# Second layer's experts: every expert multiplied with all latents, instead of 16 gathered rows per head and token

## The chip, the cores and the metric

The kernel runs on one core of one Trainium2 chip. The time is the device time of one execution in microseconds, and less is better. The core has five engines that run side by side and wait for each other through semaphores: TensorE (PE, matrix products; the trace lists its weight loads apart as PEld), VectorE (DVE), ScalarE (ACT), GpSimd (POOL) and SyncE (SP, which here only issues transfers). Transfers run on 16 DMA engines. Working memory is SBUF (128 partitions); TensorE writes to PSUM, eight banks of 128 partitions x 512 fp32 values.

## The reference, cut to what matters

Two layers run over 256 context tokens and 256 latent tokens of width 1024. Each layer is a token mixer (attention) and then a PEER expert mixer. In the second layer only the latents need an expert mixer, since only they are returned. Per token and head (8 heads), product keys choose 16 of 128 x 128 = 16384 experts; each chosen expert is one row of `u` (a dot product with the token, then GELU) and one row of `v` (added with weight gate x activation):

```
s1 = einsum('thd,hkd->thk', q[:, :, 0], sub_k1);  v1, i1 = top_k(s1, 16)
s2 = einsum('thd,hkd->thk', q[:, :, 1], sub_k2);  v2, i2 = top_k(s2, 16)
cand = v1[..., :, None] + v2[..., None, :]        # 256 candidates
top_s, top_pos = top_k(cand, 16)
expert_idx = i1 * 128 + i2 at top_pos;  gates = softmax(top_s)
a = gelu(einsum('td,thkd->thk', t, u_tab[expert_idx]))
out = einsum('thk,thkd->td', gates * a, v_tab[expert_idx])
```

Then the result is scaled by an adaLN gate, added to the stream, and the last RMSNorm with gain `norm_out` gives the output. Everything is fp32.

## The kernel before, in words

Tokens are worked in four chunks of 128 (two context, two latent). Up to about 230 us adaLN rows, norms and the first mixer run. From then on the kernel goes through units: a unit is one head of one chunk, 16 slots. `ORDER = (0, 1, 2, 3, 2, 3)` gives 48 units: 32 of the first layer, then 16 of the second layer for the latent chunks (2 and 3). For each slot GpSimd issues one indirect DMA (`indirect_dma_start`, line 712) that gathers for each of the 128 tokens the 8 KB row `u|v` of its expert, 1 MB in all, into one of up to 16 ring places of `arena`. VectorE takes the dot product of the `u` half with the token (`dots`, line 2244), ScalarE makes GELU (1624) and diagonal matrices of gate times activation (1606, 1631), and TensorE adds the `v` halves into PSUM through 64 x 64 diagonal products (`combine`, line 1369). `ring_places` and `usable` fix by hand which place each slot takes; a gather waits until the earlier holder of the place has been used (`slots_free`). VectorE chooses the experts of unit n + 2 while unit n is summed (`tops_now`, `choose`, lines 2164 to 2201), from scores of TensorE (`queries` 773, `score` 781), whose query weights SyncE loads head by head (`job`).

At `n == FIRST` (unit 32) each engine runs `second_layer()`: the grouped-query attention of the second layer. It has two halves of eight heads (chunk 2, then chunk 3; `g_attention(0)`, `g_attention(H)`), with queries and keys from `query_rows` and `last_rows` (1160), scores (1181), transposes (1189), values (1200) and output products (1211 and, at the end, `late_out`, 1234). Into the second half the kernel before weaves the first unit of chunk 2 (query jobs for 128 columns, scores, choices, its four groups of combining), and the units of the second layer follow. Work that must sit at a given position is put into the stream of units by hand: each engine's generator `lat()` yields position numbers, and `Turns` runs the next piece when that position is due. The semaphores count up through the whole program, so where a unit or job vanishes, the counts behind it change with it.

The matrix products named here have fp32 operands. `queries` shows the shape that comes back in the change:

```
for k in range(KD):
    last = nc.tensor.matmul(Q_BANK[:, side * 256 + at:side * 256 + at + width], weights[:, k, :], hT_at(k, lo, width),
                            start=(k == 0), stop=(k == KD - 1))
```

with KD = 8; `hT` holds the normed tokens turned (width on the partitions). At the end `out_rows` norms the two latent chunks and SyncE stores them; chunk 2 is stored while the units of chunk 3 run.

Of the kernel before, what the change touches and what calls it, by code (L numbers as in the profile page):

```python
# [2 lines left out]

# [5 lines left out]
ALU = mybir.AluOpType  # L9
# [3 lines left out]
P = 128  # L13
# [7 lines left out]
H = 8  # L21
# [22 lines left out]
ORDER = (0, 1, 2, 3, 2, 3)  # L44
UNITS = H * len(ORDER)
SLOTS = UNITS * TOPK
GATE_AT, FFN_AT = (8 * TOPK - 4, 20 * TOPK, 40 * TOPK - 4), 11 * TOPK + 4
# [5 lines left out]
LAST = (FIRST - 1, UNITS - 1)  # L53
LAST_BANKS = (6, 7)

# [15 lines left out]
class Turns:  # L71
# [6 lines left out]
    def run(self, position):  # L78
        while self.due is not None and self.due <= position:
            self.due = next(self.program, None)  # L80


class Kernel:
# [23 lines left out]
    def build(self):  # L107
        nc = self.nc
        with ExitStack() as ctx:
# [7 lines left out]
            self.hT_lat_flat = turned[:, KD * CTX:]  # L117
# [42 lines left out]
    def places(self):  # L160
# [63 lines left out]
        self.out_gain = self.x[:, 0, :]  # L224
        self.psq, self.pvar, self.pstd, self.prstd = (v(S, 576 + 32 * i, 8, 4) for i in range(4))
# [17 lines left out]
    def ring_places(self):  # L243

        self.place, self.freed_by, self.turn, holder = [], [], [], {}
        start = (9, 6, 0, 1, 10, 11, 7, 8) * 2 + (9, 6, 0, 1, 2, 3, 4, 5, 12, 13, 14)
        first = (6, 0, 1, 2, 3, 5, 4, 6, 0, 1, 2, 11)
        for n in range(SLOTS):
            if n < len(first):
                pos = first[n]  # L250
            elif FIRST * TOPK <= n < FIRST * TOPK + len(start):
                pos = start[n - FIRST * TOPK]
            else:
                pos = min(self.usable(n), key=lambda p: (holder.get(p, -1), p))
# [5 lines left out]
    def usable(self, n):  # L260
# [4 lines left out]
        return range(10 if n < FIRST * TOPK // 2 - 8 else 12 if n < FIRST * TOPK else 15)  # L265
# [5 lines left out]
    def trunk(self):  # L271
# [95 lines left out]
        out_ready, out_stored = sem("out_ready"), sem("out_stored")  # L367

# [61 lines left out]
        def chunk_of(n):  # L430
            return ORDER[n // H]

# [38 lines left out]
        with nc.Block() as block:  # L471
            @block.sync
            def _(sp):
# [125 lines left out]
                sp.wait_ge(raw_done, 2)  # L599
                sp.dma_start(next1[1], self.w_query_tiles(1, 3)).then_inc(next_loaded, 16)  # L600
                job(2 * H)
                sp.wait_ge(idx_ready, idx_count(FIRST - 1))
                sp.dma_start(keys_next, self.keys_of_job(1, 1)).then_inc(next_loaded, 16)
# [5 lines left out]
                sp.wait_ge(raw_done, 7)  # L609
                sp.dma_start(next1[0], self.w_query_tiles(1, 2)).then_inc(next_loaded, 16)  # L610
                sp.wait_ge(gy_done, H)
                sp.dma_start(self.wq_third[0], self.w_query_tiles(1, 4)).then_inc(w_q_loaded[0], 16)
                sp.wait_ge(ptr_done, 8)
                sp.dma_start(self.wq_third[1], self.w_query_tiles(1, 5)).then_inc(w_q_loaded[1], 16)
                sp.dma_start(self.keys_third, self.keys_of_job(1, 2)).then_inc(w_q_loaded[1], 16)
                for j in range(THIRD + 1, 3 * H):
                    job(j)
                sp.wait_ge(added, NC + CC)
                sp.wait_ge(rows_spread, 5)
                sp.dma_start(self.out_gain[0:1], d["norm_out"]).then_inc(line_landed, 16)  # L620
                sp.wait_ge(later_done, 2)
                sp.dma_start(self.gate_f[0:1], self.mod_line(1, LAT, G_F)).then_inc(line_landed, 16)
                for ready, (i, at, width) in enumerate(((0, 0, D), (1, 0, D // 2), (1, D // 2, D // 2))):
                    sp.wait_ge(out_ready, ready + 1)
                    sp.dma_start(self.out[0, i * P:(i + 1) * P, at:at + width], h[:, (CC + i) * D + at:(CC + i) * D + at + width]).then_inc(out_stored, 16)
                sp.wait_ge(out_stored, 48)

            @block.gpsimd
            def _(pool):
# [35 lines left out]
                for n in range(SLOTS):  # L665
# [7 lines left out]
                    if n == GATE_AT[2]:  # L673
                        spread(self.out_gain, 7)
                        spread(self.gate_f, 7)
# [2001 lines left out]
```

## Time and profile before

| | |
|---|---|
| median of 3 runs | 2354.15 us (2352.92 to 2356.31) |
| profiled execution: its time from first to last instruction (span) | 2354.6 us; the profile has no other time for it |
| TensorE busy / VectorE / ScalarE / GpSimd | 1642.6 / 1551.2 / 857.3 / 947.4 us |
| moved by DMA | 925.82 MB, mean 393 GB/s |
| chain that ended last: DMA / TensorE / VectorE | 45% / 27% / 15% |
| first layer's last gathered row used | about 1573 us |
| mixer of the second layer | about 1577 to 1731 us |

A busy share is the part of the span in which an engine has an instruction of its own running; TensorE's instructions are pipelined, so its durations overlap, and the distance from one start to the next tells what one costs. The chain of waits goes back from the last instruction to what released each step. The granted clock is given as a share of TensorE's full 2.4 GHz; its two levels are 1.2 and 2.4 GHz, and a number between them is a mean over time.

### The profile page before, as it was taken

The page shows a single profiled execution, that of the slowest core. Times are in us where ns is not written, and L with a number is a line of the kernel's source. Part 1 is how long each engine was busy: PE and PEld are TensorE (multiplying, and loading weights), DVE is VectorE, ACT ScalarE, POOL GpSimd, SP SyncE. Part 2 cuts the span into 40 slices and gives each one's busy share as a digit, 9 for nine tenths or more (in the row PEclk, how much of TensorE's full clock was granted, in tenths as well). Part 3 has the DMA queues.
Part 4 walks back from the last instruction along what each step waited for, and adds up shares of the span by engine and source line. Part 5 has one row for each costly group of instructions (what it writes and reads, how often), then busy time and mean ns, then how long its engine had stood idle before and what let it go on. Part 6 is the DMA issues. An engine that isn't in the chain of part 4 may idle for free.

```text
span 2354.6 us, 27362 instructions
## 1 busy us (share of the span) xinstructions
PE 1642.6 (70%) x9173; PEld 719.8 (31%) x9173; DVE 1551.2 (66%) x3640; ACT 857.3 (36%) x2552; POOL 947.4 (40%) x840
## 2 busy tenths in 40 slices
PE   7997887768777666868555655679787755555566
PEld 3644543323333222323111111125454311111111
DVE  1226676887766667877767665545767877766654
ACT  2223444436443333444423523233433333332322
POOL 1112343544454444544444444420243645444441
PEclk9998998988988788888787877689998887778768
DMA  9997899999999999999999999983699999999996
GB/s 399 377 371 293 336 397 419 421 421 411 421 421 419 420 419 420 419 420 420 420 418 408 420 422 421 421 342 134 241 388 412 420 421 421 421 422 421 421 421 289
DMA packets 140202, 925.82 MB, mean 393 GB/s; under 512 B 17031, under 2 KB 23975, under 8 KB 33310
## 3 DMA queue, kind: packets, MB, share of 16 engines
q0 software_dynamic: 112816, 807.16, 83.1%
q1 hardware_dynamic: 27102, 116.91, 12.4%
q8 instruction: 72, 1.18, 0.2%
q14 instruction: 68, 0.56, 0.1%
q10 hardware_dynamic: 144, 0.01, 0.0%
HBM read 922.87 MB, written 1.15 MB: 392 GB/s over the span
## 4 chain that ended last, share of the span: by engine, by line
DMA 45%; PE 27%; DVE 15%; issue 5%; ACT 4%; POOL 3%; SPq 0%; POOLq 0%; DVEq 0%; ACTq 0%
DMA arena<-in_uv,small 43%; PE bank L1369 11%; DVE arena L2244 8%; PE bank L773 3%; POOL arena L712 3%; PE bank L738 2%; ACT aux L1631 2%; PE bank L153 1%; PE bank L1160 1%; PE bank L920 1%; PE bank L1097 1%; PE bank L759 1%; DMA arena<-in_ada 1%; DVE aux L2166 1%; PE bank L750 1%
## 5 line engine op out<-in xcount | busy, mean ns | idle before, releaser
L712 POOL DMA_INDIRECT arena<-in_uv,small x764 | 900.9, 1179 | 1202.6 <-PE bank L1369 875.7
L1369 PE MATMUL bank<-arena,aux 64*64 64x512 f32 x5888 | 930.3, 780 | 637.7 <-ACT aux L1631 602.1
L2244 DVE CUSTOM_DVE_ANT_0 arena<-arena,h 128x1024 f32<-128x1024 f32 x764 | 920.9, 1226 | 481.2 <-DMA arena<-in_uv,small 458.6
L1369 PEld LDWEIGHTS bank<-arena,aux 64*64 64x64 f32 x5888 | 264.8, 174 | 1248.2 <-ACT aux L1631 713.5
L1624 ACT ACTIVATE small<-small 128x4 f32<-128x4 f32 (+2 forms) x208 | 43.0, 207 | 1144.7 <-DVE small L2244 1136.6
L1631 ACT ACTIVATE aux<-aux,small 128x64 f32<-128x64 f32 x768 | 207.3, 339 | 7.0 <-ACT small L1624 0.3
L1606 ACT ACTIVATE aux<-small 128x64 f32<-128x64 f32 x768 | 205.7, 339 | 11.3 <-issue 2.6
L773 PE MATMUL bank<-hT,aux 128*128 128x256 f32 (+1 forms) x752 | 163.9, 374 | 5.3 <-DMA aux<-in_w_query 2.5
L773 PEld LDWEIGHTS bank<-hT,aux 128*128 128x128 f32 x752 | 133.9, 196 | 49.4 <-issue 27.8
L1578 ACT ACT_TABLE_LOAD x67 | 86.0, 1283 | 1.2
L2244 DVE DVE_READ_ACCUMULATOR2_ANT small<- 128x1 f32 x768 | 63.4, 83 | 0.0
L148 POOL DMA_DIRECT2D mod_rows<-aux x24 | 12.4, 523 | 120.8 <-DVE aux L2031 71.0
L1595 ACT ACT_TABLE_LOAD x47 | 60.3, 1283 | 0.8
L153 PE MATMUL bank<-arena,aux 128*32 128x512 f32 x288 | 40.5, 675 | 15.1 <-DMA arena<-in_ada 8.4
L2164 DVE MAX8 aux<-bank 128x8 f32<-128x128 f32 x84 | 25.0, 298 | 35.5 <-PE bank L781 25.7
L738 PE MATMUL bank<-arena,hT 128*128 128x384 f32 x128 | 45.4, 515 | 4.1 <-ACT hT L1475 3.0
L759 PE MATMUL bank<-arena 128*128 128x256 f32 x192 | 44.8, 383 | 0.9 <-ACT h L1712 0.9
L759 PEld LDWEIGHTS bank<-arena 128*128 128x128 f32 x192 | 35.8, 190 | 11.7 <-issue 4.5
L2108 DVE TENSOR_TENSOR aux<-bank,aux 128x256 f32<-128x256 f32 x16 | 6.8, 425 | 48.3 <-ACT aux L1499 39.9
L2193 DVE TENSOR_TENSOR aux<-small 128x512 f32<-128x512 uint32 x46 | 31.8, 691 | 2.9
L2195 DVE TENSOR_TENSOR aux<-aux,small 128x512 f32<-128x512 f32 x46 | 31.8, 692 | 1.6
L738 PEld LDWEIGHTS bank<-arena,hT 128*128 128x128 f32 x128 | 25.6, 202 | 23.4 <-ACT hT L1475 4.2
(278 smaller groups left out, 1626.3 us busy)
## 6 DMA issues: line engine op xcount, KB each, us to landing
arena<-in_ada SPq DMA_DIRECT2D x36, 1024.0 KB, 9.9
aux<-in_w_query SPq DMA_DIRECT2D x43, 512.0 KB, 9.3
arena<-in_uv,small POOLq DMA_INDIRECT x764
arena<-in_w_head SPq DMA_DIRECT2D x16, 512.0 KB, 10.3
hT<-in_ada SPq DMA_DIRECT2D x7, 1024.0 KB, 8.5
arena<-in_w_qkv SPq DMA_DIRECT2D x3, 2048.0 KB, 8.5
h<-in_ada SPq DMA_DIRECT2D x5, 1024.0 KB, 12.9
arena<-in_w_o SPq DMA_DIRECT2D x4, 1024.0 KB, 10.0
```

The source lines that it names most:

```text
L153: last = self.nc.tensor.matmul(bank[s * Q:(s + 1) * Q, :], cs[:, k, :], weights[:, 2 * s:2 * s + 2, :], start=(k == 0), stop=(k == KD - 1))
L712: nc.gpsimd.indirect_dma_start(out=slot_at(pos), out_offset=None, in_=d["uv"][unit // FIRST], in_offset=bass.IndirectOffsetOnAxis(ap=self. ...
L738: last = nc.tensor.matmul(b[:, 0:HALF], hT_at(k, c * P, P), self.w_in[half][:, k, :], start=(k == 0), stop=(k == KD - 1))
L759: last = nc.tensor.matmul(b[:, half * 256:half * 256 + 256], wq_head[:, k, half * P:half * P + P], cT[:, k, at:at + 256], start=(k == 0), ...
L773: last = nc.tensor.matmul(Q_BANK[:, side * 256 + at:side * 256 + at + width], weights[:, k, :], hT_at(k, lo, width), start=(k == 0), stop= ...
L1369: last = nc.tensor.matmul(bank[2 * r + m][out:out + 64, :], self.dg[rr, (s + o) % 8, :], slot_at(at)[rr, cols], start=first, stop=False)
L1578: nc.scalar.activation(self.warm, self.iota[:, 0:1], ACT.Gelu).then_inc(warmed, 1)
L1595: nc.scalar.activation(self.gate[:, m % 4, :], self.top, ACT.Exp, bias=self.nb, accum_out=self.es).then_inc(gate_done, 1)
L1606: last = nc.scalar.mul(self.gid[:, k, :], self.ident2, self.gate[:, m % 4, g * GRP + k:g * GRP + k + 1])
L1624: nc.scalar.activation(self.w[:, n % 2, ks], self.a[:, n % 2, ks], ACT.Gelu).then_inc(gelu_done, 1)
L1631: nc.scalar.mul(self.dg[:, s % 8, :], self.gid[:, k % GRP, :], self.w[:, n % 2, k:k + 1]).then_inc(diag_ready, 1)
L2244: last = nc.vector.tensor_tensor_reduce(out=slot_at(at)[:, 0:D], in0=slot_at(at)[:, 0:D], in1=h[:, c * D:(c + 1) * D], scale=1.0, scalar=0 ...
```

## The change

The units of the second layer go: `ORDER` becomes `(0, 1, 2, 3)`, and with it go the gathers, dot products, diagonals and combining of 256 slots, the work woven into the second half's attention, and `out_rows`. `second_layer()` keeps the mixer alone, and runs after all units. A new `dense_layer()` follows on each engine, in three stages.

Stage 1, hidden values. The host lays `u` out in 128 blocks (`ut`): block b holds the 128 experts of first index b, turned. TensorE multiplies each block with all 256 latents (8 products of 128x128 by 256 columns), two blocks to a PSUM bank, four banks in turn; ScalarE writes GELU of a pair into `hidden` (`arena`), `hidden[i2, i1, token]`. SyncE streams the blocks in order, 512 KB each, into four buffers in `h`. Every ten blocks (`PERIOD`) one head's queries and scores come between; VectorE does the top-16 and picks `i1`, `i2` and the scores of the chosen 16 (`pick`), then all softmax weights at once (`share`). TensorE turns indices and weights (`flip_picks`, `flip_shares`), so that each token has a column of 128 (head, choice) entries.

Stage 2, gates. For each token two one-hot matrices of 128 entries x 128 are made from an index row: of the second index (GpSimd, all four tokens of a batch), and of the first index times the weight (VectorE for two tokens, ScalarE for two by Abs and Relu). Their product on TensorE is the token's 128 x 128 gate matrix in PSUM. 64 batches of four tokens; VectorE multiplies the gates into `hidden` in place.

Stage 3, values. For each of 128 blocks of `v` (512 KB, plain rows) TensorE adds `hidden[:, b, tokens]` x block into four PSUM banks (2 chunks x 2 halves of the width), 4 products of 128x128 by 512 columns. The last four blocks are summed bank by bank. Then gate, residual, norm and stores, by halves of 512 columns.

```diff
-ORDER = (0, 1, 2, 3, 2, 3)
+ORDER = (0, 1, 2, 3)
+STREAM = 4
+BATCH = 4
+BATCHES = CTX // BATCH
+PERIOD, SCORE_AT = 10, 4
+PICKS_AT, GATES_AT, EXP_AT = 96, 104, 47
+TAIL = STREAM
...
+        self.hidden = v(A, 0, NKEY, CTX)
+        self.stream = [hc[:, i * D:i * D + D] for i in range(STREAM)]
...
@@ SyncE
+                sp.wait_ge(ft_done, 2 * (NC + CC))
+                for i in range(2 * NKEY):
+                    if i >= STREAM:
+                        sp.wait_ge(block_used.sem, block_used.at(i - STREAM + 1))
+                    src = d["ut"][i] if i < NKEY else d["v1"][(i - NKEY) * P:(i - NKEY + 1) * P, :]
+                    sp.dma_start(self.stream[i % STREAM], src).then_inc(stream_loaded[i % STREAM].sem, 16)
+                    if i % PERIOD == PERIOD - 1 and i // PERIOD + 1 < H:
+                        dense_job(i // PERIOD + 1)
...
@@ GpSimd
+                for q in range(BATCHES):
+                    if q >= STREAM:
+                        pool.wait_ge(spread_done.sem, spread_done.at(q - STREAM + 1))
+                    for j, t in hot_tokens(q):
+                        last = nc.gpsimd.tensor_scalar(self.hot[q % STREAM][:, 0, j, :], self.iota_row, self.slot_rows[:, 1, t:t + 1], None, ALU.is_equal)
+                    last.then_inc(second_hot.sem, 1)
...
@@ TensorE
-                    g_attention(H, {0: next_score, 2: lambda: turned_transposes(7), 4: first_group, 5: tops_taken, 7: second_group})
-                    late_out(0, 3, 5)
-                    combine(FIRST, 2)
-                    late_out(0, 5, H)
+                    g_attention(H, {2: lambda: turned_transposes(7)})
+                    late_out(0)
                     late_out(1)
-                    combine(FIRST, 3)
...
+                def hidden_block(b):
+                    pe.wait_ge(stream_loaded[b % STREAM].sem, stream_loaded[b % STREAM].at(stream_turn(b)))
+                    if b >= 8 and b % 2 == 0:
+                        pe.wait_ge(hidden_done.sem, hidden_done.at(b // 2 - 3))
+                    out = bank[b // 2 % 4][:, b % 2 * CTX:b % 2 * CTX + CTX]
+                    for k in range(KD):
+                        last = nc.tensor.matmul(out, self.stream[b % STREAM][:, k * P:(k + 1) * P], hT_at(k, CTX, CTX), start=(k == 0), stop=(k == KD - 1))
+                    last.then_inc(block_used.sem, 1)
...
+                def spread_batch(q):
+                    pe.wait_ge(second_hot.sem, second_hot.at(q + 1))
+                    pe.wait_ge(first_hot.sem, first_hot.at(q + 1))
+                    pe.wait_ge(last_hot.sem, last_hot.at(q + 1))
+                    pe.wait_ge(gated.sem, gated.at(q - 3)) if q >= 4 else pe.wait_ge(hidden_done.sem, hidden_done.at(NKEY // 2 - 3 + q))
+                    for j in range(BATCH):
+                        last = nc.tensor.matmul(bank[q % 4][:, j * P:(j + 1) * P], self.hot[q % STREAM][:, 0, j, :], self.hot[q % STREAM][:, 1, j, :], start=True, stop=True)
+                    last.then_inc(spread_done.sem, 1)
...
+                def value_product(b, ci, n):
+                    return nc.tensor.matmul(sum_bank(ci, n)[:], self.hidden[:, b, ci * P:(ci + 1) * P], self.stream[b % STREAM][:, 512 * n:512 * n + 512],
+                                            start=(b == 0), stop=(b == NKEY - 1))
...
@@ ScalarE
+                        nc.scalar.activation(self.arena[:, 2 * m * CTX:2 * (m + 1) * CTX], bank[m % 4][:], ACT.Gelu).then_inc(hidden_done.sem, 1)
...
+                        hot = self.hot[q % STREAM][:, 1]
+                        for j, t in hot_tokens(q)[2:]:
+                            last = nc.scalar.activation(hot[:, j, :], self.iota_row, ACT.Abs, bias=self.slot_rows[:, 3, t:t + 1])
+                        last.then_inc(far_done.sem, 1)
+                        act.wait_ge(far_done.sem, far_done.at(q + 1))
+                        for j, t in hot_tokens(q)[2:]:
+                            last = nc.scalar.activation(hot[:, j, :], hot[:, j, :], ACT.Relu, bias=self.slot_rows[:, 2, t:t + 1], scale=self.slot_rows[:, 4, t:t + 1])
+                        last.then_inc(last_hot.sem, 1)
...
@@ VectorE
+                def near_hot(q):
+                    for j, t in hot_tokens(q)[:2]:
+                        last = nc.vector.tensor_scalar(self.hot[q % STREAM][:, 1, j, :], self.iota_row, self.slot_rows[:, 0, t:t + 1],
+                                                       self.slot_rows[:, 2, t:t + 1], ALU.is_equal, ALU.mult)
+                    last.then_inc(first_hot.sem, 1)
...
+                def gate_hidden(q):
+                    dve.wait_ge(spread_done.sem, spread_done.at(q + 1))
+                    part = self.hidden[:, :, q * BATCH:(q + 1) * BATCH].rearrange("p i t -> p t i")
+                    nc.vector.tensor_tensor(part, part, bank[q % 4][:].rearrange("p (t i) -> p t i", t=BATCH), ALU.mult).then_inc(gated.sem, 1)
```

## Rows read from the trace of the kernel before

**Rows 1.** The page: engines' busy time; GB/s in 40 slices of the span.
```profile
PE 1642.6 (70%) x9173; PEld 719.8 (31%) x9173; DVE 1551.2 (66%) x3640; ACT 857.3 (36%) x2552; POOL 947.4 (40%) x840
...
GB/s 399 377 371 293 336 397 419 421 421 411 421 421 419 420 419 420 419 420 420 420 418 408 420 422 421 421 342 134 241 388 412 420 421 421 421 422 421 421 421 289
```

**Rows 2.** Windows: busy of PE, PEld, DVE, ACT, POOL; PEclk, DMA share, GB/s.
```profile
100.00:160.00 60.00, 59.20 (x320) 35.63 (x312) 16.60 (x39) 15.01 (x45) 9.85 (x19) 1.00 0.94 375
...
1577.00:1663.00 86.00, 79.65 (x343) 48.27 (x340) 44.87 (x127) 30.08 (x98) 2.72 (x3) 1.00 0.39 144
...
1860.00:2323.00 463.00, 258.65 (x1516) 78.54 (x1520) 313.64 (x684) 151.09 (x486) 218.43 (x185) 0.77 1.01 421
```

**Rows 3.** The chain in the second layer's units: start us, us, what.
```profile
2146.18 24.18 DMA arena<-in_uv,small
2172.54 3.60 PE bank L1369 x16
```

**Rows 4.** A query side (chain, groups by form), 512-column products, a head's scores.
```profile
327.73 3.65 PE bank L773 x16
...
L773 PE MATMUL bank<-hT,aux 128*128 128x256 f32 x624 | 145.8, 388 | 2.5 <-DMA aux<-in_w_query 2.5
...
1636.63 6.88 PE bank L1160 x16
...
1744.29 1.09 PE bank L781 x8
```

**Rows 5.** The chain from the mixer's second half to the query products.
```profile
1646.14 3.85 PE bank L773 x32
...
1658.53 3.59 PE bank L773 x32
...
1723.98 3.60 PE bank L1369 x32
...
1731.84 8.86 PE bank L773 x32
```

**Rows 6.** VectorE's instructions in time: two heads' maxima in the first half.
```profile
1603.82 0.69 DVE L2362 TENSOR_REDUCE small<-bank 128x1 f32<-128x512 f32 x1
...
1606.21 0.68 DVE L2362 TENSOR_REDUCE small<-bank 128x1 f32<-128x512 f32 x1
```

**Rows 7.** Groups by form, VectorE and ScalarE: count, busy us and mean ns.
```profile
L2147 DVE TENSOR_TENSOR bank<-bank,arena 128x512 f32<-128x512 f32 x8 | 5.6, 696 | 0.3
...
L2120 DVE TENSOR_TENSOR h<-h,small 128x1024 f32<-128x1024 f32 x8 | 9.8, 1225 | 0.3
L2344 DVE TENSOR_TENSOR aux<-aux,h 128x128 f32<-128x128 f32 x16 | 4.7, 292 | 0.5
...
L1631 ACT ACTIVATE aux<-aux,small 128x64 f32<-128x64 f32 x768 | 207.3, 339 | 7.0 <-ACT small L1624 0.3
L1475 ACT ACTIVATE hT<-bank,small 128x128 f32<-128x128 f32 x24 | 8.7, 459 | 14.1 <-DVE small L2084 14.1
```

**Rows 8.** Groups by form, GpSimd: the ones that are no transfer.
```profile
L659 POOL PARTITION_BROADCAST arena<-arena x6 | 9.8, 1683 | 0.1
...
L630 POOL IOTA small<- 128x16 int32 x1 | 0.1, 141 | 9.9 <-issue 9.9
```

**Rows 9.** VectorE in time: two top-16 and a choice, first and last instruction.
```profile
1747.59 0.30 DVE L2164 MAX8 aux<-bank 128x8 f32<-128x128 f32 x1 [6.31 <-ACT arena L1562]
...
1757.19 0.17 DVE L2198 SCALAR_TENSOR_TENSOR small<-small 128x16 int32<-128x16 f32 x1
```

**Rows 10.** DMA issues: count, KB each, median us from issue to landing.
```profile
aux<-in_w_query SPq DMA_DIRECT2D x43, 512.0 KB, 9.3
...
arena<-in_w_query SPq DMA_DIRECT2D x1, 512.0 KB, 3.4
```

**Rows 11.** The chain's last products and the tail.
```profile
2336.87 7.97 PE bank L1332 x36
...
2349.22 0.75 DVE h L2395
```

More of the change, by code:

```diff
@@ L80, in run, with at @@
             self.due = next(self.program, None)
+@dataclass(frozen=True)
+class Again:
+    sem: object
+    base: int
+    def at(self, count):
+        return self.base + count
 class Kernel:
@@ L623, in _ @@
[L623 to L626, printed above, removed]
+                sp.wait_ge(slots_free, FIRST * TOPK // 2)
+                sp.dma_start(self.iota_row, d["iota"]).then_inc(iota_loaded.sem, 16)
@@ L628, in _ @@
+                for ci in range(CC):
+                    for m in range(2):
+                        sp.wait_ge(out_ready, 2 * ci + m + 1)
+                        sp.dma_start(self.out[0, ci * P:(ci + 1) * P, 512 * m:512 * m + 512], self.last_rows[ci][:, 512 * m:512 * m + 512]).then_inc(out_stored, 16)
+                sp.wait_ge(out_stored, 64)
             @block.gpsimd
@@ new lines, in flip_picks, with flip_shares @@
+                def flip_picks():
+                    pe.wait_ge(picked.sem, picked.at(1))
+                    for side in range(2):
+                        for ci in range(CC):
+                            last = nc.tensor.transpose(bank[6][:, side * CTX + ci * P:side * CTX + ci * P + P], self.picks[:, ci, side, :], ident[:])
+                    last.then_inc(flipped.sem, 1)
+                def flip_shares():
+                    pe.wait_ge(weighed.sem, weighed.at(1))
+                    for ci in range(CC):
+                        last = nc.tensor.transpose(bank[7][:, ci * P:ci * P + P], self.shares[:, ci, :], ident[:])
+                    last.then_inc(flipped.sem, 1)
@@ new lines, in share @@
+                def share():
+                    best = self.best.rearrange("p c (h k) -> p (c h) k", h=H)
+                    part = self.shares.rearrange("p c (h k) -> p (c h) k", h=H)
+                    shape = [P, CC * H, TOPK]
+                    link(nc.vector.tensor_tensor(part, best, best[:, :, 0:1].broadcast_to(shape), ALU.subtract))
+                    dve.sem_inc(shifted.sem, 1)
+                    dve.wait_ge(shares_done.sem, shares_done.at(1))
+                    link(nc.vector.tensor_reduce(self.share_sum, part, AX.X, ALU.add))
+                    link(nc.vector.reciprocal(self.share_inv, self.share_sum))
+                    link(nc.vector.tensor_tensor(part, part, self.share_inv.unsqueeze(2).broadcast_to(shape), ALU.mult))
+                    dve.sem_inc(weighed.sem, 1)
```

387 lines of the change are left out of this document (188 added, 199 removed).

## The prediction

> **What bounds the kernel now.** I read the engine table first, then the slices, then stages, then the chain of waits. No engine is full: TensorE is busy 70% of the span, and outside one dip the DMA engines move 420 GB/s [rows 1]. By stages: from 1860 to 2323 us, some eleven units (16 gathers each) of the second layer's experts, the DMA share is 1.01 at 421 GB/s while TensorE is busy 259 of 463 us [rows 2]. The chain says the same: 24.2 us of waiting for gathered rows, then 3.6 us of TensorE, again and again [rows 3]. So the second layer's experts run at the speed of the gathers: 256 of 1 MB each (128 rows of 8 KB), 1.05 MB / 421 GB/s = 2.49 us each, 637 us in all. They start inside the mixer; from its end, where the query products of both latent chunks start (1731.8 us [rows 5]), to the last product (2344.8 [rows 11]) it is 613 us. The change takes this bound away; what matters is what TensorE then costs.
>
> **The price of a TensorE instruction.** The trace records each fp32 product twice: the query product of one side is 8 instructions in the code (KD = 8), and the rows count 16 for it. Of 256 columns there are 6 + 8 + 6 heads of two sides, 40, one of them with its weights in another tile; 39 x 16 is the 624 of the form row [rows 4]. Reading a record as an instruction would halve everything below. So: one side, 8 instructions 128x128 by 256 columns, 3.65 us in the chain at x16; 8 instructions by 512 columns, 6.88 us, 0.86 us each; the four score products of a head 1.09 us [rows 4]. The clock granted in the dense stretches is 1.00, the 2.4 GHz level (100 to 160 us, 1577 to 1663), against 0.77 where TensorE is busy little more than half [rows 2]. Two sides in a row take 8.86 us at the low clock behind a pause and one side 3.65 at the high one [rows 4, 5]; the 128-column job of 32 records, at 3.59, has 0.112 us a record. 16 records at the pace of the 512-column ones would be 3.44. I take 3.60, with 3.50 and 3.70 as ends.
>
> **Part 1, nothing before 1577 us moves.** The first layer's order, gathers and products stay, and its last gathers and the loads behind them end as before.
>
> **Part 2, the mixer gets shorter.** Out of its way go two 128-column query jobs (3.85 and 3.59 us [rows 5]), a score each, four groups of combining (3.60 us each, one is the row at 1723.98), and on VectorE the top-16, choices and dots. The second half's attention can start near 1655.7 instead of 1662.1 us (3.85 + 3.59, less about 1.0 that the last turned query then waits for VectorE). Its pace is then VectorE's, maximum to maximum 2.39 us [rows 6]: 8 heads 19.1, the query rotation among them about 3, the last head's transposes and values about 2.5, so 1680.5; then 16 output products at 0.86 = 13.8, to 1694.3; from the last of them to the turned rows 7.9 us as before (1723.98 to 1731.84, the combining there hid in it). The dense part starts at about 1702, 30 us earlier than the row of 1731.84. Bounds 1697 and 1712.
>
> **Part 3, every expert's hidden value.** 128 blocks of 8 products by 256 columns, the same shape as a query side, and 16 query sides: 144 x 3.60 = 518.4 us. Eight heads' scores 8 x 1.09 = 8.7, six transposes about 0.7. Sum 528 (bounds 144 x 3.50 and 144 x 3.70: 513 and 543), to 2230. Beside it: GELU of 128x512 for each pair of blocks is about 0.7 us on ScalarE every 7.2 us. VectorE does per head and chunk two top-16 and one pick, 1747.59 to 1757.4 = 9.8 us [rows 9], 19.6 us a head against ten blocks and two sides, 43 us: hidden, all heads done near block 80, before the transposes at 96. The table stream is 512 KB per block: 1.25 us at 421 GB/s against 3.6. A quiet 512 KB load landed in 3.4 us, the median in the crowded queue was 9.3 [rows 10]; SyncE issues block i when block i-4 has been used, three blocks = 10.8 us ahead, so both ends fit. The weights' jobs sit in the same SyncE queue, but each waits for a product that is then already past (query and keys of a head are used by block 10h+4, the job is issued after block 10h+9). The first blocks are issued at the last transposes, 1.8 us before the dense part, and block 0 is wanted after a 3.6 us query side. No stall, cost nothing; without this cover the first would cost 2 us.
>
> **Part 4, gates laid out and multiplied in.** 64 batches of four latents. Per batch TensorE has four 128-column products, 0.9 to 1.1 us (as the scores). VectorE: one 128x512 product from PSUM, 0.70 [rows 7], and two 128x128 compares at 0.29 (the two-input form) or a little less: 1.25 us. ScalarE: two Abs with a pointer bias and two Relu with pointer scale and bias; a 128x64 with a pointer is 0.339, a 128x128 with two is 0.459 [rows 7]. Back to back each costs less, the 768 of the 64-column form are busy 207 us, 0.27 each: I take 0.32 and 0.41, and with the wait between the pairs 1.6 us. GpSimd: four 128x128 compares, which no row shows. Below I bound one by the IOTA of 16 columns, 0.141, above by a 1024-column broadcast, 1.68 [rows 8]; I take 0.4 to 0.45, nearer the low end by its size, 1.7 us a batch. Rings of four batches decouple the engines, so the slowest sets the pace: ScalarE and GpSimd together make 1.8 us, 64 x 1.8 = 115, plus 4 us for handing over at both ends (last GELU, first one-hot, last product and multiplication). 119 us, to 2349. Bounds: VectorE's 1.25 gives 84; GpSimd at 1.68 per compare gives 6.7 a batch, 430.
>
> The multiplication walks `hidden` at a step of 1 KB. No row has such a step; the lower bound is the 0.70 us above, the upper the 1024-element form, 1.23 [rows 7], for twice the time per element: VectorE 1.8 us a batch, just at my pace. The Trainium skill, SBUF — State Buffer, section on Door 1, says that accesses crossing to a new 16-byte line pay a penalty. By it every element of this walk is such a crossing, and the sum would be mine to some 10 us more, no row here shows which; without the rule it stays.
>
> The Trainium skill, GPSIMD Engine Reference, section 3.1, gives about 2.6 cycles per element for two-input elementwise work, and a dispatch on top; for 128 elements at its 1.2 GHz that is an estimate of 0.28 us plus dispatch for one compare, 1.1 us and more for four. No run here shows it; the sum would go down to ScalarE's 1.6, 106 us.
>
> **Part 5, the value products.** 128 blocks of four products by 512 columns: 512 x 0.86 = 440 us. Stream per block 1.25 against 3.44; the first four blocks load during part 4. To 2789.
>
> **Part 6, the tail.** After the last product: multiply and add of the last half 1.3 (VectorE is some 2.8 us behind with the first chunk), squares, root and reciprocal 1.5, two scaled halves 1.4, store about 4: 11 us. Before, from the last product at 2344.8 to the end it was 9.8 [rows 11].
>
> **Sum.** 1702 + 528 + 119 + 440 + 11 = 2800 us of span. The profiled span before, 2354.6, is the median 2354.15 within 0.02%, so no correction. Behind the mixer's end stood 623 us before (1731.8 to 2354.6) and stand 1098 after; less the 30 that the mixer gives back that is 445 us more, 19% slower.
>
> **Rivals.**
> - *GpSimd sets part 4.* For: the compare is unseen, VectorE's compares share the stage. Against: the small IOTA takes 0.14 us [rows 8]. At 1.0 us per compare a batch is 4 us: 260 instead of 119, 2940. Chance 0.12.
> - *The clock does not hold.* For: the dense rows are 60 and 86 us long, these stretches 530 and 440. Against: 1.00 in both dense windows [rows 2]. At a mean of 0.90: 968 / 0.9 = 1076, 2910. Chance 0.07.
> - *The stream starves TensorE.* Decides when a load takes over 10.8 us from its issue. At 14 us a block cycle is (14 + 3.6) / 4 = 4.4: 256 x 0.85 = 218 more, 3020. Against: gathers are gone, the queue carries a third of its rate. Chance 0.04.
> - *The other side: an instruction is one record.* If a block of 8 products by 256 columns cost 1.8 us and a value block 1.72, parts 3 and 5 would be 268 and 220, the sum 2320, faster by 1.5%. It decides from a block price below 1.9 us. Against: 624 records for 39 sides [rows 4]. Chance 0.02.
> - Main forecast, parts 3 and 5 at 3.6 and 3.44 us a block, part 4 at 1.25 to 2.3 us a batch: 0.75.
>
> **Numbers.** The likeliest is 2800. Its own bounds: low 1697 + 513 + 84 + 438 + 10 = 2742; high 1712 + 543 + 151 (2.3 a batch) + 445 + 12 = 2863. The range reaches into the first two rivals: 2750 to 2880. A change of 0.2% either way could not be told from none; slower by more than that 0.975, within 0.005, faster 0.02.
>
> **What would show it.** TensorE busy near 100% with clock 1.00 for two stretches, 528 us and 440 us, DMA share near 0.35 in the first and 0.37 in the second; 16 records per 3.6 us; a first hidden block near 1706; 64 batches in 115 us with ScalarE or GpSimd without gaps; no wait of TensorE for the stream. Wrong if a block costs far from 3.6 us, if part 4 lasts over 150 us, or if the mixer ends after 1712.

## The result, and the profile after

The median is 2818.05 us (2816.26 to 2824.05, four runs) against 2354.84 us in four runs of the kernel before: ratio 1.197 [1.195, 1.199]. The forecast was 2800. The profiled execution of after has a span of 2822.3 us and is the longest of the four, some 6 us above the median; stages below are read from it.

The page of after: busy time of the engines, the granted clock and GB/s in 40 slices, and the two table streams (count, KB each, median us to landing).

```profile
PE 2307.2 (82%) x10635; PEld 1300.3 (46%) x10635; DVE 1352.5 (48%) x3258; ACT 783.4 (28%) x2200; POOL 789.3 (28%) x838
...
PEclk9989888988878789778776999999999868999999
...
GB/s 404 377 319 321 393 419 421 409 422 418 420 420 420 420 420 419 421 421 413 421 421 421 240 1 121 158 139 161 144 149 152 94 1 60 152 153 154 151 156 112
...
h<-in_ut SPq DMA_DIRECT2D x128, 512.0 KB, 3.6
h<-in_v SPq DMA_DIRECT2D x128, 512.0 KB, 3.6
```

Against [rows 1], the GB/s row falls in the last 16 slices from about 420 to about 150 (and to about nothing in stage 2): the tables are read at a third of the speed at which the gathered rows came. TensorE's busy time grew by 665 us. Windows of after, one in each dense stage (same columns as [rows 2]):

```profile
1750.00:1850.00 100.00, 100.00 (x473) 88.25 (x472) 39.85 (x138) 8.33 (x14) 0.00 (x0) 1.00 0.45 147
2250.00:2350.00 100.00, 72.65 (x344) 62.38 (x344) 80.00 (x129) 66.74 (x172) 100.00 (x172) 0.70 0.00 1
2450.00:2550.00 100.00, 100.00 (x234) 44.27 (x233) 0.00 (x0) 0.00 (x0) 0.00 (x0) 1.00 0.50 152
```

In stages 1 and 3 TensorE is full at clock 1.00 and the DMA engines are half idle. In stage 2 it is GpSimd that is full, and TensorE runs at a mean clock of 0.70. Where [rows 3] had a wait for gathered rows and 3.6 us of TensorE in turn, the chain is now TensorE alone, but for the gates and one load near the end. Groups by form from 1690 us on (count, busy us, mean ns, idle before):

```profile
L1316 PE MATMUL bank<-hT,h 128*128 128x256 f32 x2048 | 446.3, 379 | 0.0
L1346 PE MATMUL bank<-h,arena 128*128 128x512 f32 x1024 | 442.6, 595 | 5.1 <-DMA h<-in_v 3.8 <-DVE arena L2523 1.4
...
L2523 DVE TENSOR_TENSOR arena<-arena,bank 128x512 f32<-128x512 f32 x64 | 82.9, 1295 | 110.8 <-PE bank L1341 110.6
...
L759 POOL TENSOR_SCALAR hT<-aux 128x128 f32<-128x128 f32 x128 | 75.2, 610 | 0.0
...
L2008 ACT ACTIVATE hT<-hT,aux 128x128 f32<-128x128 f32 x64 | 28.2, 487 | 1.1
...
L2004 ACT ACTIVATE x<-aux 128x128 f32<-128x128 f32 x64 | 22.1, 392 | 19.8 <-PE bank L1341 19.8
...
L2515 DVE TENSOR_SCALAR x<-aux 128x128 f32<-128x128 f32 x64 | 21.4, 386 | 0.2 <-DVE aux L2509 0.2
```

128 blocks of 8 products left 2048 records, 128 blocks of 4 left 1024: two records an instruction, as was read from [rows 4]. The chain of after, mixer to first blocks (answers to [rows 5]):

```profile
1649.55 1.09 PE bank L1190 x4
1650.64 9.43 PE bank L1182 x16
...
1711.66 6.38 PE bank L819 x16
1718.04 3.45 PE bank L1316 x16
```

L1182 is the product of [rows 4] that took 6.88 us there, L819 the query side (L773 before). The chain of after in stage 2:

```profile
2224.01 4.66 POOL x L759 x8
2228.67 4.63 POOL hT L759 x8
2233.30 4.64 POOL x L759 x8
```

Eight compares are two batches: 2.32 us a batch, all of it GpSimd's. The chain of after at the end (answers to [rows 11]):

```profile
2789.65 3.88 PE bank L1346 x9
...
2793.54 3.59 DMA h<-in_v
...
2797.27 16.60 PE bank L1346 x32
```

Before the load the value products cost 0.431 us a record (3.88 / 9), behind it 0.519 (16.60 / 32); the granted clock from 2797 to 2814 us is 0.84.

Term by term, us:

| term | predicted | measured | difference |
|---|---|---|---|
| dense part starts | 1702 | 1711.7 | +9.7 |
| stage 1, hidden values | 528 | 508.0 | -20.0 |
| stage 2, gates | 119 | 147.8 | +28.8 |
| stage 3, values | 440 | 446.4 | +6.4 |
| tail | 11 | 8.4 | -2.6 |
| span | 2800 | 2822.3 | +22.3 |

### The profile page after: what moved, and what is told of

Read it like the earlier page. It is cut to its first block, busy times and chain, and to the rows that moved or that the text cites. A ratio compares the mean times of both kernels' runs of the same rounds, so it can differ in the third digit from the quotient of the medians.

```text
span 2822.3 us, 29565 instructions
## 1 busy us (share of the span) xinstructions
PE 2307.2 (82%) x10635; PEld 1300.3 (46%) x10635; DVE 1352.5 (48%) x3258; ACT 783.4 (28%) x2200; POOL 789.3 (28%) x838
## 4 chain that ended last, share of the span: by engine, by line
PE 54%; DMA 26%; POOL 7%; DVE 7%; issue 4%; ACT 3%; SPq 0%; POOLq 0%; DVEq 0%; ACTq 0%
DMA arena<-in_uv,small 24%; PE bank L1346 16%; PE bank L1316 16%; PE bank L1452 7%; PE bank L819 4%; DVE arena L2304 3%; POOL hT L759 2%; POOL x L759 2%; POOL arena L750 2%; PE bank L784 2%; PE bank L172 1%; ACT aux L1690 1%; PE bank L805 1%; PE bank L942 1%; PE bank L1119 1%
## 5 line engine op out<-in xcount | busy, mean ns | idle before, releaser
L1452 PE MATMUL bank<-arena,aux 64*64 64x512 f32 x3936 | 628.7, 784 | 395.2 <-ACT aux L1690 366.2
L750 POOL DMA_INDIRECT arena<-in_uv,small x508 | 596.3, 1174 | 745.2 <-PE bank L1452 616.6
L2304 DVE CUSTOM_DVE_ANT_0 arena<-arena,h 128x1024 f32<-128x1024 f32 x508 | 613.6, 1227 | 324.8 <-DMA arena<-in_uv,small 320.9
L1452 PEld LDWEIGHTS bank<-arena,aux 64*64 64x64 f32 x3936 | 177.6, 174 | 799.8 <-ACT aux L1690 436.4
L1346 PE MATMUL bank<-h,arena 128*128 128x512 f32 x1024 | 442.6, 595 | 5.1 <-DMA h<-in_v 3.8
L1316 PE MATMUL bank<-hT,h 128*128 128x256 f32 x2048 | 446.3, 379 | 0.0
L1316 PEld LDWEIGHTS bank<-hT,h 128*128 128x128 f32 x2048 | 388.4, 190 | 52.4
L1346 PEld LDWEIGHTS bank<-h,arena 128*128 128x128 f32 x1024 | 195.3, 191 | 251.7 <-issue 250.2
L759 POOL TENSOR_SCALAR x<-aux 128x128 f32<-128x128 f32 x128 | 75.3, 611 | 660.7 <-DVEq L2510 584.1
L819 PE MATMUL bank<-hT,aux 128*128 128x256 f32 (+1 forms) x768 | 174.3, 383 | 2.1 <-ACT hT L1502 2.1
L819 PEld LDWEIGHTS bank<-hT,aux 128*128 128x128 f32 x768 | 143.1, 197 | 42.7 <-issue 22.0
L2523 DVE TENSOR_TENSOR arena<-arena,bank 128x512 f32<-128x512 f32 x64 | 82.9, 1295 | 110.8 <-PE bank L1341 110.6
```

The costliest lines, as they stand in the source:

```text
L750: nc.gpsimd.indirect_dma_start(out=slot_at(pos), out_offset=None, in_=d["uv0"], in_offset=bass.IndirectOffsetOnAxis(ap=self.idx[:, unit % ...
L759: last = nc.gpsimd.tensor_scalar(self.hot[q % STREAM][:, 0, j, :], self.iota_row, self.slot_rows[:, 1, t:t + 1], None, ALU.is_equal)
L1316: last = nc.tensor.matmul(out, self.stream[b % STREAM][:, k * P:(k + 1) * P], hT_at(k, CTX, CTX), start=(k == 0), stop=(k == KD - 1))
L1346: return nc.tensor.matmul(sum_bank(ci, n)[:], self.hidden[:, b, ci * P:(ci + 1) * P], self.stream[b % STREAM][:, 512 * n:512 * n + 512], s ...
L1452: last = nc.tensor.matmul(bank[2 * r + m][out:out + 64, :], self.dg[rr, (s + o) % 8, :], slot_at(at)[rr, cols], start=first, stop=False)
L2304: last = nc.vector.tensor_tensor_reduce(out=slot_at(at)[:, 0:D], in0=slot_at(at)[:, 0:D], in1=h[:, c * D:(c + 1) * D], scale=1.0, scalar=0 ...
```

## The experiments

The theory: stages 1 and 3 are TensorE's fp32 products alone, stage 2 is GpSimd's compares, and the late start is a pause of TensorE in the mixer. Ratios are to the kernel before. A figure for which no interval is given is from one execution.

### One compare instead of four (e1)

The one-hots of the second index for three of the four tokens are left out; the four products share the one that is left.

```diff
-                    for j, t in hot_tokens(q):
+                    for j, t in hot_tokens(q)[:1]:
                         last = nc.gpsimd.tensor_scalar(self.hot[q % STREAM][:, 0, j, :], ...
-    nc.tensor.matmul(..., self.hot[q % STREAM][:, 0, j, :], self.hot[q % STREAM][:, 1, j, :], ...)
+    nc.tensor.matmul(..., self.hot[q % STREAM][:, 0, 0, :], self.hot[q % STREAM][:, 1, j, :], ...)
```

> Stage 2 with one GpSimd compare per batch instead of four; the other three are left out and the four products share the one matrix. Theory (the four compares of 0.60 us set the pace of 2.33 us a batch): the pace falls to the next engine, VectorE with 1.30 + 2 x 0.35 = 2.0 us less some overlap, or TensorE at the low clock with 2.08 us, so stage 2 shortens from 147.8 us to about 130 to 137 us. Rival (the pace is the round trip of waits between the engines, or TensorE at the low clock): stage 2 stays within 4 us of 147.8. Second rival (GpSimd and VectorE slow each other): the two 128x128 compares of VectorE fall from a median of 0.35 to below 0.30 us as well.

Measured: 2782.68 us; stage 2 from 2211.7 to 2324.4, 112.7 us instead of 147.8. GpSimd's compares were the bound. My own number, 130 to 137 us, was too high: it added durations (1.30 + 2 x 0.35 us), where the starts lie 1.22 and 0.25 us apart, or it kept TensorE at the low clock. The sign of the second rival is not there: the median of VectorE's compares went from 0.35 to 0.33 us, not below 0.30. A window of this kernel inside the stage:

```profile
2235.00:2300.00 65.00, 42.69 (x304) 36.74 (x304) 65.00 (x113) 61.00 (x160) 29.63 (x38) 1.00 0.00 1
```

VectorE is full now (65.00 of 65.00), and the clock is 1.00 where after had 0.70, although only GpSimd's compares went: the low clock went with the slow pace and did not set it. The chain of this kernel gives VectorE's pace, two compares and the product by the gates, 1.73 us a batch:

```profile
2240.37 1.22 DVE arena L2523
2241.59 0.50 DVE hT L2515 x2
2242.09 1.22 DVE arena L2523
```

### The product by the gates without its step (e2)

On top of e1; the product goes through 512 neighbouring values, so it multiplies other values than it should.

```diff
-part = self.hidden[:, :, q * BATCH:(q + 1) * BATCH].rearrange("p i t -> p t i")
+part = self.arena[:, 512 * q:512 * q + 512]
-nc.vector.tensor_tensor(part, part, bank[q % 4][:].rearrange("p (t i) -> p t i", t=BATCH), ALU.mult)
+nc.vector.tensor_tensor(part, part, bank[q % 4][:], ALU.mult)
```

> As the run with one compare, and VectorE multiplies the gates into a contiguous stretch of the hidden values instead of at a step of 1 KB (the values land in other places, so the result is another one). Theory (the step costs): the 128x512 product falls from 1.30 to about 0.70 us; stage 2 is then set by ScalarE at about 1.7 us a batch or TensorE, 112 to 135 us. Rival (the product with one PSUM operand costs 1.30 us in itself): it stays at 1.30 us and stage 2 equals that of the run with one compare.

Measured: 2770.48 us, stage 2 98.8 us, below the 112 to 135 that I expected. Groups of this kernel between 2225 and 2305 us:

```profile
L2523 DVE TENSOR_TENSOR arena<-arena,bank 128x512 f32<-128x512 f32 x54 | 37.1, 688 | 15.7 <-PE bank L1341 15.3
...
L759 POOL TENSOR_SCALAR x<-aux 128x128 f32<-128x128 f32 x28 | 16.8, 601 | 25.0 <-PE bank L1341 25.0
```

The 1 KB step is worth 1.30 against 0.69 us for the same 512 values. Behind it ScalarE sets the pace, 0.59 + 0.88 us in the chain of this kernel:

```profile
2240.51 0.59 ACT x L2004 x2
...
2241.13 0.88 ACT x L2008 x2
2242.01 0.59 ACT x L2004 x2
```

### Half the products of each hidden block (e3)

Four of the eight products of a block are left out.

```diff
-                    for k in range(KD):
+                    for k in range(KD // 2):
-                        ... start=(k == 0), stop=(k == KD - 1))
+                        ... start=(k == 0), stop=(k == KD // 2 - 1))
```

> Stage 1 with 4 of the 8 products of every block (the other half of the width is left out). Theory (stage 1 is TensorE alone at 0.431 us for 128x128 by 256 columns): stage 1 falls by 128 x 4 x 0.431 = 221 us, from 508 to 287 us, and the DMA share in it nearly doubles. Rival (the table stream holds the blocks at 3.4 us): stage 1 falls by less than 100 us. With the landing of 3.6 us and four buffers a block could go down to (3.6 + 1.73) / 4 = 1.33 us, so the stream should not show.

Measured: 2598.7 us. Stage 1 took 292.5 instead of 508.0 us. 512 instructions fewer at 0.431 us (3.45 / 8) are 220.7; 215.5 came back. Most of the 5 us that are missing are waits for loads. They come once in some ten blocks, where the next head's weights are in the same queue; between them the stream brings a block every 1.73 us without a wait (24 blocks in the second row), as these rows of this kernel's chain show:

```profile
1751.50 5.80 DMA h<-in_ut
...
1955.39 41.49 PE bank L1316 x192
```

So stage 1 of after is TensorE's products, and the stream would keep up at twice their pace but for the places where the weights come between.

### No pause in the mixer, a shorter tail group (e4)

```diff
-                    turned_transposes(6)
                     query_rows(7, 1)
+                    turned_transposes(6)
...
-TAIL = STREAM
+TAIL = 3
```

> Two places that the forecast missed. In the mixer TensorE does the last queries before it turns the sixth instead of after; at the end three blocks instead of four are summed bank by bank. Theory (the wait of 3.75 us for VectorE at 1645.8 us lowers the clock, so that the queries take 9.4 instead of 6.9 us; the last table block is asked for only when its buffer is free, and lands 3.6 us later with nothing to do): the dense part starts about 6 us earlier, near 1706, and the wait of 3.6 us near the end goes, total 9 us less (ratio 0.997). Rival (the clock falls anyway, or VectorE's chain sets the mixer): the dense part starts less than 2 us earlier and only the 3 us at the end come.

Measured: 2810.21 us, ratio 1.194 [1.192, 1.195], 7.8 us below after by the medians, where I expected 9. TensorE in time, kernel after:

```profile
1644.70 1.09 PE L779 MATMUL bank<-ident,h 128*128 128x128 f32 x8 [0.61 <-DVE h L2096]
1649.55 1.09 PE L1190 MATMUL bank<-ident,aux 128*128 128x128 f32 x4 [3.75 <-DVE aux L2406]
1650.43 9.63 PE L1182 MATMUL bank<-arena,hT 128*128 128x512 f32 x16
```

The chain of e4:

```profile
1643.74 7.13 PE bank L1182 x16
...
1702.63 5.26 PE bank L819 x16
```

In after, TensorE stood 3.75 us for VectorE's rotated rows, and the 16 records behind the pause took 9.63 us (9.43 in the chain, which counts from the end of the product before); put before that wait, the same ones took 7.13. From the transposes of L779 to the first dense product there are 67.0 us in after and 60.9 in e4. One pair of executions overstates it. In all eight kernels with the old order (after, e1, e2, e3, e5, e6, e7, e9) TensorE stood 3.75 us, but the 16 records took 7.75 to 9.43 us in the chain and the way to the dense part 63.2 to 67.0, 65.1 in the mean; in the three with the new order (e4, e8, e10) they are 7.13 each and 59.6 to 60.9. So the order is worth about 5 us. The dense part of e4 starts at 1702.6 us, but 3.0 of the 9.0 us less are of the first layer, whose end moves by some us from one execution to the next (the transposes start at 1640.0 to 1645.9 in these eleven kernels). At the end, e4 asks for the last table block one block earlier: the row of 3.59 us is gone, and stage 3 with the tail is 449.0 instead of 454.8 us.

### One of four compares on VectorE (e5)

```diff
-                    for j, t in hot_tokens(q):
+                    for j, t in hot_tokens(q)[:3]:
                         last = nc.gpsimd.tensor_scalar(...)
...
+                    for j, t in hot_tokens(q)[3:]:
+                        last = nc.vector.tensor_scalar(self.hot[q % STREAM][:, 0, j, :], self.iota_row, self.slot_rows[:, 1, t:t + 1], None, ALU.is_equal)
                     last.then_inc(first_hot.sem, 1)
```

> The whole computation with GpSimd doing three of a batch's four compares and VectorE the fourth. Theory (the slowest engine sets stage 2): GpSimd 3 x 0.60 = 1.8 us, VectorE 1.30 + 3 x 0.30 = 2.2 us less the overlap, TensorE at the low clock 2.08: stage 2 from 147.8 to about 133 to 142 us, total 6 to 15 us less. Rival (the pace is a round trip of waits): no change, within 3 us.

Measured: 2803.21 us, ratio 1.190 [1.188, 1.192]; stage 2 127.0 us. A window of this kernel inside the stage:

```profile
2235.00:2300.00 65.00, 42.26 (x263) 36.67 (x262) 65.00 (x133) 53.05 (x139) 65.00 (x100) 0.90 0.00 1
```

VectorE and GpSimd are both full. The stage came out below the 133 to 142 us expected of it, as in e1 because VectorE's starts lie closer than its durations; its pace is VectorE's, 1.22 + 0.51 + 0.20 = 1.93 us in this kernel's chain, and GpSimd, with a compare at 0.67 us, is at 2.0.

### The upper halves of the fp32 values (e6)

The products of stages 1 and 3 read the upper 16 bits of each fp32 value as bf16; the lower 16 bits are left out. Transfers, stages and counts stay.

```diff
+        self.high = lambda t: t.bitcast(mybir.dt.bfloat16).rearrange("p (n two) -> p n two", two=2)[:, :, 1]
-nc.tensor.matmul(out, self.stream[...][:, k * P:(k + 1) * P], hT_at(k, CTX, CTX), ...)
+nc.tensor.matmul(out, self.high(self.stream[...][:, k * P:(k + 1) * P]), self.high(self.hT_lat_flat[:, k * CTX:(k + 1) * CTX]), ...)
```

(and the same around both operands of the value product)

> Stages 1 and 3 with the upper 16 bits of every fp32 operand, read in place at a step of 4 bytes as bf16; the lower halves are left out, so products are less exact. The bytes streamed stay the same. Theory (TensorE's passes are the bound; a bf16 product takes one pass of a quarter of the time): a block of stage 1 needs 0.9 us and one of stage 3 0.86 us of TensorE, both below the stream's 1.25 us, so the stream becomes the bound at 1.25 to 1.4 us a block: stage 1 508 to about 230 us (with 16 fp32 query sides, 55 us, and scores), stage 3 446 to about 170 us, total about 2260 us, below the kernel before. Rival (the operands' bytes per column set the time, not the passes): blocks stay above 1.7 us and the total above 2380 us.

Measured: 2326.4 us, ratio 0.988 [0.987, 0.990], above the 2260 that I expected. Stage 1 took 249 us (about 230 expected) and stage 3 203 (about 170). A window of this kernel in stage 3:

```profile
2150.00:2290.00 140.00, 96.81 (x360) 27.64 (x360) 0.00 (x0) 0.00 (x0) 0.00 (x0) 1.00 0.94 335
```

and its chain there, four products and then a wait:

```profile
2196.49 1.09 PE bank L1347 x4
...
2197.60 5.74 DMA h<-in_v
2203.34 0.05 issue
2203.39 1.09 PE bank L1347 x4
```

Four records for four instructions: one each, where fp32 had two. Four take 1.09 us where fp32 took 3.44. So the stream is the bound, at 335 GB/s and not at the 421 that the gathers had [rows 2]. DMA share 0.94 says that the engines are nearly always busy with something; it does not say that they are at their speed.

### 1 MB transfers, with 8 KB and with 4 KB pieces (e7, e9)

e6 with two blocks to a transfer, in four buffers of 1 MB (two of them in places free during the stages, so that the one-hots are made only behind stage 1). In e7 the host lays two blocks side by side, 8 KB to a partition; in e9 each partition takes two pieces of 4 KB.

```diff
+        self.pair = [hc[:, 0:2 * D], hc[:, 2 * D:4 * D], self.x[:, 0:2, :].rearrange("p a b -> p (a b)"), self.hT_ctx_flat]
-                for i in range(2 * NKEY):
-                    if i >= STREAM:
-                        sp.wait_ge(block_used.sem, block_used.at(i - STREAM + 1))
+                for i in range(NKEY):
+                    if i in (NKEY // 2 + 2, NKEY // 2 + 3):
+                        sp.wait_ge(spread_done.sem, spread_done.at(BATCHES))
+                    elif i >= 4:
+                        sp.wait_ge(block_used.sem, block_used.at(2 * (i - 4) + 2))
-                    sp.dma_start(self.stream[i % STREAM], src)...
+                    sp.dma_start(self.pair[i % 4], d["ut"][i] if i < NKEY // 2 else d["v1"][i - NKEY // 2])...
```

> The kernel with the upper halves (the lower halves left out), with the tables streamed as 64 pairs of blocks, 1 MB each with 8 KB per partition in one piece, in four buffers of 8 KB; the one-hots are made only after stage 1, since two buffers lie where they go. In the run with 512 KB loads of 4 KB pieces stage 3 ran at 335 GB/s and 1.58 us a block, although the DMA share was 0.94. Theory (the length of the piece sets the rate, as the gathers of 8 KB moved 421 GB/s): 1.25 to 1.30 us a block, stage 3 from 203 to about 162 us, stage 1 from 249 to about 190 to 205 us. Rival (TensorE and the handing over of buffers set it): stage 3 stays above 190 us. Stage 2 grows by 1 to 4 us for the first one-hots.

> The same as the run with pairs (upper halves, the lower ones left out; four buffers of 8 KB, 1 MB per transfer), but the tables lie in the memory as before, so each partition gets two pieces of 4 KB. Theory (the length of the piece): stage 3 stays near 1.56 us a block, 200 us. Rival (bytes in flight, which are twice those of the run with 512 KB loads): stage 3 falls to about 162 us as with 8 KB pieces.

Measured: e7 2245.45 us, e9 2256.63, one execution each. Stage 3 took 203 us in e6, 168 in e9 and 160 in e7; stage 1 249, 209 and 208. Stage 3 in a window, of e7:

```profile
2080.00:2200.00 120.00, 94.40 (x378) 33.38 (x387) 0.00 (x0) 0.00 (x0) 0.00 (x0) 1.00 1.01 421
```

and of e9:

```profile
2080.00:2200.00 120.00, 92.39 (x372) 32.72 (x378) 0.00 (x0) 0.00 (x0) 0.00 (x0) 1.00 1.02 408
```

From 335 to 408 GB/s with pieces of the same length, from 408 to 421 with longer ones: the larger transfers were the main thing, and the length of the piece, on which my theory stood, the smaller one. Whether the size of one transfer or the sum of four in flight matters is not told apart: no run had eight transfers of 512 KB. The Trainium skill, DMA: Bandwidth & Descriptors, section Bandwidth, advises transfers of at least 1 MiB for 75% or more of the peak; the direction agrees, though at 512 KB, four at a time, e6 reached 335 GB/s, 80% of the 421 that is the most seen here.

### The remedies together (e8, e10)

e10 is the whole computation in fp32: e4's order (not its `TAIL`), e5's compares and e7's transfers. e8 is the same with e6's halves, so the lower 16 bits are left out there too.

> Pairs of 8 KB pieces and upper halves (the lower ones left out), with GpSimd doing three of four compares and the last queries ahead of the turning. Theory (each gain is in a stage of its own, so they add): from 2326 us less 41 (stage 3), 45 to 60 (stage 1), 21 (stage 2), 6 (mixer): 2200 to 2215 us, 6% below the kernel before. Rival (a stage that gets shorter uncovers another wait, for instance the choice of experts on VectorE, which needs 157 us in all and cannot end before the last head's scores): stage 1 stays above 225 us and the total above 2240.

> The whole computation in full fp32 with everything found so far that leaves the arithmetic alone: pairs of blocks of 1 MB, GpSimd three of four compares, the last queries ahead of the turning. Theory (TensorE's fp32 passes hold stages 1 and 3 at 3.45 and 3.44 us a block, whatever the stream does): stage 1 stays at 508 us, stage 3 at 440 to 443 us without the wait of 3.6 us, the rest gives 21 + 6 us less and 2 to 4 more for the first one-hots: about 2790 us, ratio to the kernel before 1.184. Rival (the stream took part in the time of the blocks): stage 1 or 3 falls by more than 10 us and the total below 2775 us.

Measured: e8 2214.16 us, ratio 0.940 [0.937, 0.942]; e10 2784.24 us, ratio 1.183 [1.180, 1.185], both where they were expected. By stages against after, e10 gained 12.0 us before the dense part (1699.7), 1.2 in stage 1, 23.9 in stage 2 and 4.9 behind it. Of the 12.0 the mixer's order has 7.3, in this pair of executions; the other 4.7 lie before the transposes of L779, in code that is the same. By the medians e10 is 33.8 us below after. A window of e10 in stage 1:

```profile
1750.00:1850.00 100.00, 100.00 (x477) 88.37 (x476) 34.96 (x124) 8.92 (x15) 0.00 (x0) 1.00 0.43 150
```

TensorE full, the stream at 150 GB/s with 1 MB transfers as with 512 KB ones: the waits around the products are gone, and the kernel is still 18% slower. Stage 2 still takes 124 us, but without it the time would be about 2660 us (an estimate, 2784 - 124), above the 2354 of before. The loss is the price of fp32 products.

## Why the prediction was right, and where its terms were off

**The price of a TensorE instruction** carried the forecast. Reading a record as half an instruction put stages 1 and 3 at 968 us; they took 954. Behind the mixer's end stood 623 us before, and 1110.6 stand now (2822.3 - 1711.7): 488 more, less 20 that the mixer gave back, is the 468 between the spans. e3 shows the price by taking half of it away; e6 (0.988) and e10 (1.183) show that it decides the sign. The rival "an instruction is one record" is dead (2048 records for 1024 instructions). The 2800 is nearer than its terms: their misses add up to 67.5 us and leave 22.3, since part 3 came out short by about what part 4 came out long. That is luck.

**Part 1** held: the last products of the first layer end at 1577.8 us before and at 1578.4 after; in e1 and e10 they end some 4 us earlier.

**Part 2, the mixer's end, +9.7 us.** The step said that the last turned query costs about 1.0 us of waiting for VectorE. It left out that the jobs taken away had filled TensorE there: it stood 3.75 us, and the products behind took 9.43 instead of 6.88 us [rows 4]. That is 5.3 us (2.75 + 2.55); about 1.2 us came back, since a score and its wait went too and I had not deducted them, and attention began at 1659.9 instead of 1655.7. From there to the output products it took 29.1 us, where my terms have 24.8, at a clock of 0.88; what is behind took 1.0 more than the 21.7 of the sum. This long stretch was not taken apart by a run of its own. Part of the miss belongs to the one execution: the same code began its dense part at 1703.6 us in e1 and 1704.4 in e3, and at 1712.0 in e9. What was wrong in the step stands in each of them: a wait of 3.75 us, not of 1.0. A filler taken away is priced by the wait it covered and by the clock behind that wait, not by its own length.

**Part 3, -20 us.** A block at the high clock costs 3.45 us, the pace that I had worked out from the 512-column row (3.44) and then rounded up to 3.60 towards the row of a lone side, 3.65. 144 x 0.15 = 21.6. The scores gave 1.6 us more (0.89 a head), and the first side, behind a wait of 6.0 us and at a clock of 0.57, took 2.9 back (6.38 us). In e3 a side behind a wait took 3.72 us and the next one 3.45, so what a lone side has too much lies at its start and end.

**Part 4, +28.8 us, the worst term.** GpSimd's compare was put at 0.40 to 0.45 us, and took 0.60: four make 2.33 us a batch, not 1.8. The rival "GpSimd sets part 4" had the right engine and, at 1.0 us, the wrong price: its 260 us were 112 too many, where mine were 29 too few. ScalarE's two pairs, 1.6 us in the forecast, take 1.47 (e2). The bound between 0.14 and 1.68 us [rows 8] was honest, and the pull to the low end by size alone was the error. By the cycles per element of the Trainium skill's GPSIMD Engine Reference, section 3.1, my estimate was 0.28 us plus a dispatch; 0.60 would leave 0.32 for the dispatch, which no run here splits.

**The stepped product.** Of the two ends, 0.70 and 1.23 us [rows 7], it was the upper one and a bit more: 1.30 (e2 has 0.69 without the step). In after it cost nothing, since GpSimd at 2.33 hid it; it sets the pace as soon as GpSimd is relieved (e1, e5). By the rule of the Trainium skill's SBUF — State Buffer, section on Door 1, an access that crosses to a new line pays a penalty, and here every element does; the trace agrees in direction, and measures 1.2 ns more for each of the 512 values.

**Part 5, +6.4 us.** The products took what was said, 0.86 each. Not foreseen: the last block is asked for only when the fourth before it has been used, and with the last four summed bank by bank TensorE waited 3.6 us for it. The 32 records behind the wait then took 16.60 us instead of the 13.8 that the pace before it makes, 2.8 more, as behind the pause of part 2. e4 removes both.

**Part 6, -2.6 us.** The sum let VectorE be 2.8 us behind with the first chunk at the last product. In after the chain goes to the last half at once (2813.86 to 2813.89), and the tail is 8.4 us. It is 8.4 in e10 too, where TensorE has no wait there; with three blocks bank by bank instead of four (e4) it is 9.0. So four blocks a bank leave VectorE the time for the halves before.

**Clock and stream.** Both rivals failed in the dense stages: clock 1.00, no wait in stage 1, one of 3.6 us in stage 3. The stream landed in 3.6 us, near the 3.4 of the quiet load of [rows 10]. The DMA share was 0.45 to 0.50 instead of 0.35 at the forecast GB/s, so a share of 1.00 does not mean 421 GB/s for these transfers.

## What to carry to other kernels

Before rows are no longer gathered but everything is multiplied, compare a gathered MB's time with what fp32 products over the whole table take, and read the price of an instruction, not of a record, from a run of many in a row. Where it goes the wrong way, overlap and order give back per cents; only cheaper products changed the sign here. When filler work goes, look at what waited behind it, and ask which operation of a new stage has no row in the trace: here that one was the worst term.

## What the runs showed of the hardware

- A GpSimd compare of 128 values took 0.60 us (medians of after, e2 and e5; 0.78 in e1); the means inside stage 2 are 0.61 in after, 0.60 in e2, 0.67 in e5 and 0.76 in e1. The stepped product of VectorE is not what lengthens it: compares that lay wholly within one such product took 0.60 to 0.62 us (64 in after, 87 in e5, 7 in e1). Each one above 0.65 us in these four kernels lay in part beside VectorE's own compares, as here in e1:

```profile
2241.49 0.60 DVE L2515 TENSOR_SCALAR hT<-aux 128x128 f32<-128x128 f32 x2
2241.54 0.88 ACT L2008 ACTIVATE hT<-hT,aux 128x128 f32<-128x128 f32 x2
2241.69 0.79 POOL L759 TENSOR_SCALAR x<-aux 128x128 f32<-128x128 f32 x1 [0.94 <-PE bank L1341]
2242.00 1.31 DVE L2523 TENSOR_TENSOR arena<-arena,bank 128x512 f32<-128x512 f32 x1
```

That alone does not do it either: 109 compares of after lay in part beside VectorE's compares and in part beside the product, and took 0.61 in the mean. No run takes VectorE's compares away, so the cause is open.

- TensorE's clock was 0.70 in stage 2 of after, where four products came every 2.33 us, and 1.00 in e1, where they came every 1.73. The busy share hides this: it was 73% in after and 66% in e1 (42.69 of 65), because products at the low clock last longer (376 ns a record in after, 284 in e1).
- The same 16 records of L1182 took 6.88 us in a full stretch, and 7.75 to 9.43 behind a pause of 3.75 us in eight executions.
- Four transfers of 512 KB in flight moved 335 GB/s at a DMA share of 0.94, four of 1 MB 408 to 421 at 1.02 and 1.01.
